# Padding in front of h_lo and of each of the six slab tensors of the weight ring

**Profiler page.** One profiled execution on the slowest core, in us unless ns is written; L12 is line 12 of the kernel. 1 busy time (PEld: TensorE's weight loads), 2 busy tenths in 40 slices (PEclk: granted clock), 3 DMA queues, 4 the chain that ended last, 5 costly groups with the idle time before them and its releaser, 6 DMA issues.

```text
span 1487.4 us, 24141 instructions
## 1 busy us (share of the span) xinstructions
PE 1447.8 (97%) x9839; PEld 1289.1 (87%) x9839; DVE 756.0 (51%) x1419; ACT 697.4 (47%) x1020; POOL 862.1 (58%) x364
## 2 busy tenths in 40 slices
PE   7999999999999999999999999999999999899998
PEld 7976778988998897777898889889999988799997
DVE  5978867422112697886742221229994454321112
ACT  5644225545444564422454444454445655643444
POOL 5710000878888671000087888868885536688886
PEclk9999999999999999999999999999999999999999
DMA  7633344556666563333455677556664433456664
GB/s 202 182 90 85 91 108 132 195 173 192 189 186 192 158 170 89 89 96 103 143 195 176 187 217 237 185 156 186 189 193 123 133 115 114 142 183 188 195 184 142
DMA packets 321555, 234.48 MB, mean 158 GB/s; under 512 B 9446, under 2 KB 304901, under 8 KB 321444
## 3 DMA queue, kind: packets, MB, share of 16 engines
q1 hardware_dynamic: 321444, 232.93, 52.6%
HBM read 231.82 MB, written 1.09 MB: 157 GB/s over the span
## 4 chain that ended last, share of the span: by engine, by line
PE 86%; issue 4%; ACT 4%; POOL 3%; DVE 2%; DMA 1%; SPq 0%; DVEq 0%; POOLq 0%; ACTq 0%
PE ps L726 20%; PE ps L2049 13%; PE ps L1112 7%; PE ps L1114 7%; PE ps L1113 7%; PE ps L2029 6%; PE ps L2031 6%; PE ps L2030 6%; POOL w_lo L1340 3%; DMA raw<-in_w_in_dram 1%; PE ps L1187 1%; PE ps L2169 1%; PE ps L2183 1%; PE ps L2150 1%; PE ps L1224 1%
## 5 line engine op out<-in xcount | busy, mean ns | idle before, releaser
L1340 POOL TENSOR_TENSOR w_lo<-raw,w_hi 128x1024 fp32r<-128x1024 f32 (+1 forms) x206 | 491.5, 2400 | 478.6 <-ACT w_hi L1374 478.2
L794 POOL TENSOR_TENSOR w_lo<-raw,w_hi 128x1024 fp32r<-128x1024 f32 x154 | 370.4, 2415 | 136.1 <-ACT w_hi L816 135.7
L1374 ACT ACTIVATE w_hi<-raw 128x1024 fp32r<-128x1024 f32 (+1 forms) x206 | 217.1, 1058 | 212.5 <-PE ps L726 93.3
L1112 PE MATMUL ps<-h_hi,w_hi 128*128 128x256 f32 x864 | 243.7, 282 | 1.5 <-DVE h_lo L977 1.3
L1113 PE MATMUL ps<-h_lo,w_hi 128*128 128x256 f32 x864 | 241.6, 280 | 0.0
L1114 PE MATMUL ps<-h_hi,w_lo 128*128 128x256 f32 x864 | 241.6, 280 | 0.0
L2029 PE MATMUL ps<-h_hi,w_hi 128*128 128x256 f32 (+1 forms) x816 | 229.4, 281 | 6.1 <-DVE h_lo L1648 4.1
L2031 PE MATMUL ps<-h_hi,w_lo 128*128 128x256 f32 (+1 forms) x816 | 227.3, 279 | 0.0
L2030 PE MATMUL ps<-h_lo,w_hi 128*128 128x256 f32 (+1 forms) x816 | 227.2, 278 | 0.0
L816 ACT ACTIVATE w_hi<-raw 128x1024 fp32r<-128x1024 f32 x154 | 161.9, 1058 | 136.8 <-PE ps L1114 73.2
L2049 PE MATMUL ps<-hN,raw 128*128 128x256 f32 x768 | 174.9, 383 | 0.0
(11 more groups left out here) (340 smaller groups left out, 2438.5 us busy)
## 6 DMA issues: line engine op xcount, KB each, us to landing
raw<-in_w_in_dram SPq DMA_DIRECT2D x160, 512.0 KB, 3.7
raw<-in_w_ff_dram SPq DMA_DIRECT2D x128, 512.0 KB, 4.0
raw<-in_w_ffn_in_dram SPq DMA_DIRECT2D x44, 512.0 KB, 3.8
raw<-in_w_ffn_out_dram SPq DMA_DIRECT2D x22, 512.0 KB, 3.2
raw<-in_w_out_dram SPq DMA_DIRECT2D x16, 512.0 KB, 4.2
raw<-in_w_br_gla_dram SPq DMA_DIRECT2D x8, 512.0 KB, 3.6
raw<-in_w_br_mla_dram SPq DMA_DIRECT2D x8, 512.0 KB, 3.9
raw<-in_w_br_s_dram SPq DMA_DIRECT2D x8, 512.0 KB, 3.4
```

The lines of the kernel that those rows point to most:

```text
L794: nc.gpsimd.tensor_tensor(out=w_lo[(NS * L + i) % RING][:, 0:kt * n], in0=raw[(NS * L + i) % RING][:, 0:kt * n], in1=w_hi[(NS * L + i) % R ...
L1112: MM(out, w[0], x[0], start=first_k, stop=False, skip_group_check=skip)
L1340: nc.gpsimd.tensor_tensor(out=w_lo[(NS * l + i) % RING][:, 0:kt * n], in0=raw[(NS * l + i) % RING][:, 0:kt * n], in1=w_hi[(NS * l + i) % R ...
L1374: A_(w_hi[(NS * l + i) % RING][:, 0:kt * n], raw[(NS * l + i) % RING][:, 0:kt * n], ACT.Copy)\
```

**Timings so far.**

| | us |
|---|---|
| median of 3 runs | 1488.42 |
| lowest and highest | 1484.78, 1492.31 |
| the profiled execution, its own time | 1489.16 |
| its span | 1487.4 |
| PE busy | 1447.8 (97%) |
| PEld busy | 1289.1 (87%) |
| POOL busy | 862.1 (58%) |
| DVE busy | 756.0 (51%) |
| ACT busy | 697.4 (47%) |

**Reference program.**

```python
for l in range(2):
    h = rms_norm(x, norm1_g[l])
    z = h @ w_in[l]
    ...                                   # o_a, o_b, o_c from z
    merged = g0 * (o_a @ w_br_mla[l]) + g1 * (o_b @ w_br_gla[l]) + g2 * (o_c @ w_br_s5[l])
    x = x + merged @ w_out[l]
    h2 = rms_norm(x, norm2_g[l])
    x = x + jnp.square(jax.nn.relu(h2 @ w_ff1[l])) @ w_ff2[l]

h = rms_norm_2(x, g_pre_mix)
z = h @ w_in_2
...                                       # y_attn, y_conv from z
x = x + rms_norm_2(merged @ w_mix_out, g_post_mix)
h = rms_norm_2(x, g_pre_ffn)
gate, up = jnp.split(h @ w_ffn_in, 2, axis=-1)
x = x + rms_norm_2((jax.nn.silu(gate) * up) @ w_ffn_out, g_post_ffn)
```

**Modification.** A gap of 32 bytes goes in front of `h_lo`. The one gap of 64 bytes in front of the ring becomes six, so that, counted from `h_hi` and leaving out multiples of 4096 bytes, `h_lo` stands at 32 bytes, `w_hi0` to `w_hi2` at 64, 128 and 192, and `w_lo0` to `w_lo2` at 256, 288 and 320. The views of `MD` move with the tensors under them, and all that lies behind the ring moves by 256 bytes. No instruction is added or taken away, and none changes its shape.

```diff
@@ -224,7 +224,7 @@
     HALF_IN = {0: 5, 2: 6, 4: 7}
     NU = U_FF + NCH
     PG_BANKS = 3
-    W_OFF = 16
+    H_OFF, HI_OFF, LO_OFF = 8, [16, 32, 48], [64, 72, 80]
     PGF = 2
 
     ctx = ExitStack()
@@ -242,13 +242,20 @@
         xt = sb("xt", [P, NT, DM])
         hN = sb("hN", [P, KD, T])
         mid = ExitStack()
-        MD = sb("MD", [P, 10240 + W_OFF], c=mid)
+        MD = sb("MD", [P, 10240 + LO_OFF[RING - 1]], c=mid)
         mid.close()
         h_hi = sb("h_hi", [P, KD, T], f32r)
-        h_lo = sb("h_lo", [P, KD, T], f32r)
-        sb("w_off", [P, W_OFF])
-        w_hi = [sb(f"w_hi{i}", [P, SLAB], f32r) for i in range(RING)]
-        w_lo = [sb(f"w_lo{i}", [P, SLAB], f32r) for i in range(RING)]
+        gaps = [H_OFF] + HI_OFF + LO_OFF
+        gaps = [b - a for a, b in zip([0] + gaps, gaps)]
+
+        def placed(i, name, shape):
+            if gaps[i]:
+                sb(f"gap_{name}", [P, gaps[i]])
+            return sb(name, shape, f32r)
+
+        h_lo = placed(0, "h_lo", [P, KD, T])
+        w_hi = [placed(1 + i, f"w_hi{i}", [P, SLAB]) for i in range(RING)]
+        w_lo = [placed(1 + RING + i, f"w_lo{i}", [P, SLAB]) for i in range(RING)]
         sq = sb("sq", [P, KD, T])
         cst = sb("cst", [P, consts_dram.shape[1]])
         raw = [sb(f"raw{i}", [P, SLAB]) for i in range(RING)]
@@ -312,12 +319,12 @@
 
 
         q = MD[:, 0:2048].rearrange("p (h t) -> p h t", h=HEADS)
-        kk = MD[:, 2048:4096].rearrange("p (h t) -> p h t", h=HEADS)
-        Vt = MD[:, W_OFF + 4096:W_OFF + 5120].rearrange("p (b n) -> p b n", b=NT)
-        Pb = [MD[:, W_OFF + 5120 + 512 * i:W_OFF + 5632 + 512 * i] for i in range(2)]
-        PTs = [MD[:, W_OFF + 6144 + 512 * i:W_OFF + 6656 + 512 * i] for i in range(2)]
-        qsq = MD[:, W_OFF + 5120:W_OFF + 7168].rearrange("p (h t) -> p h t", h=HEADS)
-        rr = MD[:, W_OFF + 7168:W_OFF + 8192].rearrange("p (a t) -> p a t", a=4)
+        kk = MD[:, H_OFF + 2048:H_OFF + 4096].rearrange("p (h t) -> p h t", h=HEADS)
+        Vt = MD[:, HI_OFF[0] + 4096:HI_OFF[0] + 5120].rearrange("p (b n) -> p b n", b=NT)
+        Pb = [MD[:, HI_OFF[1] + 5120 + 512 * i:HI_OFF[1] + 5632 + 512 * i] for i in range(2)]
+        PTs = [MD[:, HI_OFF[2] + 6144 + 512 * i:HI_OFF[2] + 6656 + 512 * i] for i in range(2)]
+        qsq = MD[:, HI_OFF[1] + 5120:HI_OFF[1] + 7168].rearrange("p (h t) -> p h t", h=HEADS)
+        rr = MD[:, LO_OFF[0] + 7168:LO_OFF[0] + 8192].rearrange("p (a t) -> p a t", a=4)
         r_hi, r_lo = (w_lo[i][:, :].rearrange("p (a t) -> p a t", a=4) for i in (1, 0))
         kpe_g, kpe_r = fr[:, 0, 0, :], fr[:, 0, 1, :]
 
@@ -334,7 +341,7 @@
 
         Bp = WK[:, 0:1024].rearrange("p (r j i) -> p r j i", r=2, j=SJ)
         CC = WK[:, 1024:2048].rearrange("p (r q g n) -> p r q g n", r=2, q=4, g=2)
-        W4 = [[MD[:, W_OFF + 8192 + 512 * i:W_OFF + 8704 + 512 * i].rearrange("p (j t) -> p j t", j=2) for i in range(4)],
+        W4 = [[MD[:, LO_OFF[1] + 8192 + 512 * i:LO_OFF[1] + 8704 + 512 * i].rearrange("p (j t) -> p j t", j=2) for i in range(4)],
               [Z[:, Z_CQ + 2 * i:Z_CQ + 2 * i + 2, :] for i in range(4)]]
 
         ps = ctx.enter_context(nc.psum_tensor("ps", [P, 8 * 512], f32))
```

**Outcome.** The edit cost 0.77% of the run time.

| | before | after |
|---|---|---|
| median, us | 1490.96 | 1500.67 |
| lowest and highest, us | 1484.78, 1492.31 | 1499.27, 1501.08 |
| span of the profiled execution, us | 1487.4 | 1497.5 |

The change made the kernel slower: ratio 1.0077, 95% interval 1.0061 to 1.0093 (the ratio of the two medians alone is 1.0065), about 10 us. The median of before is over more runs than the one given ahead of the prediction.

What follows compares the result with a forecast made beforehand. The prediction took TensorE, with 86% of the chain of waits, to set the end. It expected the matmul pace and the sum to stay: 1488 us less perhaps 2, so 1486 us, range 1464 to 1499.

Steps and rivals of the forecast that it cites:

- the pace of the matmuls to stay: TensorE's matmuls: no change of pace expected, 1488 us less perhaps 2; chance of same 0.54.
- TensorE sets the end: Whole kernel: TensorE holds 86% of the chain of waits, 59% in the three-matmul products and L726.
- the change acts only through the pace of its matmuls: TensorE: no instruction added or removed, so only SBUF distance between streamed tiles and loaded weights could change the time.
- The step that failed: Matmuls of 256 columns: same operands and distances take 113.3 or 117.8 ns, so something other than distance makes the difference.
- The second argument: TensorE matmuls: loss of 11 and 20 ns grows with columns, leaving some 2 ns each for weight-load collisions.
- strongest way to slower: Products by L2029 and L1112: weight loads collide with the stream, 4.5 ns on all 5040 matmuls, 1510 us.
- lower bound: All 5040 product matmuls at 113.3 ns save 23 us, L726's 1320 in proportion some 12 more: 1454 us.

**Why the prediction was wrong.**

The prediction expected the pace of the matmuls to stay, and forecast 1486 us with a range of 1464 to 1499. Measured were 1500.67 us.

The main cause of the measured loss: the product matmuls of 256 columns start further apart, 118.3 ns instead of 116.1 in the mean, because `h_hi`, `h_lo` and the weight slabs stand at other distances from each other. Over 5040 matmuls that is 11.4 us, and the change cost 9.7 us in the medians. That it is these distances, and nothing else that the change moved, is shown by four kernels. With only the tensors behind the ring moved by the same 256 bytes the kernel took 1490.2 us, against 1490.8 before. With `h_lo` moved by 32 bytes it took 1503.7, and with only the six slabs spread 1498.1. With `h_hi`, `h_lo` and the ring moved by 32 bytes together, which leaves the distances among them as they were though `h_lo` stands 32 bytes off its old place again, it was not slower: 1484.8 us against 1491.4 before. The views of `MD` moved as well, but no instruction of the third block's feed-forward uses them, and it lost too: 8.50 us for three slabs where it had been 8.18 and 8.48.

Point by point:

- That TensorE sets the end and that the change acts only through the pace of its matmuls was right. The other engines did not move: VectorE, ScalarE and GpSimd were busy for the same time to within 0.8 us, and TensorE was idle for 38.0 us instead of 39.6.
- The step that failed: the prediction saw the same operands at the same distances run at 113.3 ns in one stretch and at 117.8 in another, and took this to show that something other than distance sets the pace. The observation was right and the conclusion wrong. Both levels belong to that one set of distances: at it, a slab (24 matmuls) runs at either, and 87 of 210 slabs ran at the lower. With `h_lo` moved alone, with `h_lo` and all `w_lo` moved, or with the change, no slab did; with only the slabs spread, 6 did. A level that comes and goes at fixed addresses does not make the addresses unimportant; the addresses decide which levels there are.
- The second argument was also wrong. It said that a collision between a weight load and the stream would cost the same for each load, and that only some 2 ns a matmul were left for it, because what a matmul takes beyond its columns grows with them (11 ns at 256, 20 at 512). Distance can cost more than that. With `h_lo` at 32 and all `w_lo` at 256 bytes from `h_hi`, the step from an `h_lo` matmul to the next grew from 116.2 to 123.6 ns, 7.4 ns.
- The prediction's strongest way to slower, new distances that cost the product matmuls 4.5 ns each, 1510 us, was of the right kind and twice too large: the change cost 2.3 ns in the mean. Before, two fifths of the slabs were at 113.3 and the rest already at 117.8, so most of what was lost, 1.7 ns, was the lower level of those two fifths; the other 0.5 ns is a pace above 117.8.
- The 512-column matmuls did not move in proportion, as the prediction had assumed for its lower bound: the 1032 with `c_hi` or `c_lo` won 1.6 ns each, the 288 with `h_hi` or `h_lo` lost 2.5. The plain float32 products stayed at 215.9 ns.

The Trainium skill says, in "TensorE: Matmul & The Clock Gate", section "Step-by-step: what each phase is for", that TensorE has two read ports to SBUF, one for the operand that streams and one for the weights, so that loading the next weights takes no read bandwidth from the running matmul. In this case's runs the pace depended on where the tiles stand all the same: moving `h_lo` by 32 bytes took the mean from 116.1 to 118.9 ns. Whether the stream meets the load beside it is not shown; with the distance between each stream and the load behind it kept at 64 bytes, and `h_lo` and `w_lo` both moved by 32, the kernel still took 1502.1 us.

The Trainium skill, in "TensorE: Matmul & The Clock Gate", section "Wait — 56ns, not 53.3ns?", gives columns divided by 2.4 GHz plus about 2.5 ns from start to start at the full clock; an estimate from it for 256 columns is 109.2 ns. No slab here ran at that; the lower level was 113.3.

What stays open is the rule behind it: which pair of tiles has to stand how far apart, and what puts a slab at 113.3 or at 117.8 ns where both exist. The distances among `h_hi`, `h_lo` and the slabs do not settle the latter: moved together by 32 bytes, they had 168 of 210 slabs at the lower level instead of 87. That the slots of the ring stand at unequal distances, the obvious guess for the loss, is not it: with all slots alike and the distances of slot 0 the kernel was the slowest, 1506.7 us.

**What to carry to other kernels.**

Where TensorE sets the end with back-to-back matmuls, read the distance between starts in the timeline, by line and by slab, and not only the busy share, which stayed at 97% through a loss of 10 us. Padding in SBUF is then no neutral edit: 32 bytes in front of one tensor moved this kernel by 0.9%, with the same instructions, and its sign has to be measured. If a pace comes at two levels at the same addresses, first ask whether the edit keeps the distances under which the better one exists.

**What was not expected of the hardware.**

- Before the change, float32r matmuls of 256 columns ran at one of two levels, 113.3 or 117.8 ns from start to start, at a granted clock of 0.998 over the span (the 2.4 GHz level), and kept it through whole slabs. The level differed between one slab and the next at 60 of the 65 places where other matmuls or a step of 180 ns and more stood between them, and at 3 of the 144 others; in the third block's feed-forward before the change the level alternated from chunk to chunk (8.18 and 8.48 us for 72 matmuls).
- Moving `h_hi`, `h_lo` and the ring together by 32 bytes raised the share of slabs at the lower level from 87 to 168 of 210 and made the kernel faster, ratio 0.9956 (0.9940 to 0.9971).
- Plain float32 matmuls (`hN` with `raw`) did not show any of this: 215.9 ns for 256 columns in every kernel. Their two tiles stood at two distances only, 256 bytes apart.
